# First feed-forward part: the reciprocal of the root moved ahead of three of the four sums of x

### What does this kernel compute?

```python
def rms_norm(x, g):
    xf = x.astype(jnp.float32)
    y = xf * lax.rsqrt(jnp.mean(xf * xf, axis=-1, keepdims=True) + NORM_EPS)
    return (y * g.astype(jnp.float32)).astype(x.dtype)

def swiglu(x, w_in, w_out):
    g, u = jnp.split(x @ w_in, 2, axis=-1)
    return (jax.nn.silu(g) * u) @ w_out
...
    h = x
    for i in range(DEPTH):
        h = h + 0.5 * swiglu(rms_norm(h, ffn1_norm[i]), ffn1_w_in[i], ffn1_w_out[i])
        ...
```

### What does the change do?

T1 no longer stands ahead of the reciprocal. In the first feed-forward part VectorE now does: T0, reciprocal, g and u of the first pair, the first product, T1, g and u of the second pair, T2, the second product, T3. In all five parts, the gate g is multiplied with `rstd` ahead of u in the first plain pairs (four pairs in the first part, two in the others), and a wait holds the product back until u is written. No work is added or removed, but for that wait.

```diff
@@ -1033,12 +1033,15 @@
         def take_gate(j, p):
+            gate_first = isinstance(j, int) and j < 2 * PLAIN_FIRST[i]
             dve.wait_ge(unit_used, j * 2 + (U.base + 2))
-            if is_plain(j):
+            if is_plain(j) and not gate_first:
                 dve.tensor_tensor(u_bank(p)[:], u_bank(p)[:], rstd[:], ALU.mult)
             if not isinstance(j, int) or j:
                 dve.wait_ge(taken, j * 2 + U.rbase)
             dve.tensor_tensor(gbuf[:], g_bank(p)[:], rstd[:], ALU.mult).then_inc(taken, 1)
+            if gate_first:
+                dve_chain(dve, dve.tensor_tensor(u_bank(p)[:], u_bank(p)[:], rstd[:], ALU.mult))
@@ -1068,10 +1071,14 @@
         n0 = pair_at(at, 0)
-        for j in range(n0):
-            take_gate(j, j % 2)
-            dve_x_sum(dve, i, gain, 2 + j)
-            product(j, j % 2)
+        if i == 0:
+            take_gate(0, 0)
+            product(0, 0)
+            dve_x_sum(dve, i, gain, 1)
+            take_gate(1, 1)
+            dve_x_sum(dve, i, gain, 2)
+            product(1, 1)
+            dve_x_sum(dve, i, gain, 3)
@@ -3284,7 +3291,6 @@
         dve_x_sum(dve, 0, gain_of("ffn1_norm", 0), 0)
-        dve_x_sum(dve, 0, gain_of("ffn1_norm", 0), 1)
         dve_norm_rstd(dve, 0)
         dve_ffn(dve, 0, gain_of("ffn1_norm", 0))
```

### What does the profiler show before the change?

One profiled execution on the slowest core, in us unless ns is written; L12 is line 12 of the kernel. 1 busy time (PEld: TensorE's weight loads), 2 busy tenths in 40 slices (PEclk: granted clock), 3 DMA queues, 4 the chain that ended last, 5 costly groups with the idle time before them and its releaser, 6 DMA issues.

```text
span 2834.5 us, 45729 instructions
## 1 busy us (share of the span) xinstructions
PE 2801.3 (99%) x16460; PEld 2399.2 (85%) x16460; DVE 1652.0 (58%) x2696; ACT 1346.6 (48%) x2076; POOL 1570.8 (55%) x872
## 2 busy tenths in 40 slices
PE   7999999999999999999999999999999999999999
PEld 6998877899889998888999886765688888799987
DVE  6777147577616774135777416589788363467730
ACT  5554256555525554243555333566444344455531
POOL 5775445677546774443777443158633373377743
PEclk9999999999999999999999999999999999999999
DMA  3223322222332233332223332112222242122332
GB/s 136 104 104 113 104 82 82 90 104 104 104 102 92 104 107 106 99 110 84 90 104 122 99 105 71 48 50 67 82 75 75 97 148 75 52 93 109 111 102 76
DMA packets 80684, 267.89 MB, mean 95 GB/s; under 512 B 11168, under 2 KB 13216, under 8 KB 80560
## 3 DMA queue, kind: packets, MB, share of 16 engines
q1 hardware_dynamic: 77904, 262.01, 27.7%
q10 hardware_dynamic: 2656, 4.26, 0.5%
HBM read 263.09 MB, written 2.10 MB: 94 GB/s over the span
## 4 chain that ended last, share of the span: by engine, by line
PE 93%; DVE 4%; ACT 2%; issue 1%; DMA 0%; POOL 0%; ACTq 0%; SPq 0%; DVEq 0%
PE bank L460 17%; PE bank L461 17%; PE bank L462 17%; PE bank L701 10%; PE bank L703 10%; PE bank L702 10%; PE bank L532 1%; PE bank L534 1%; PE bank L533 1%; PE bank L1620 1%; PE bank L2032 1%; PE bank L2894 1%; PE bank L2630 0%; PE bank L2041 0%; PE bank L2610 0%
## 5 line engine op out<-in xcount | busy, mean ns | idle before, releaser
L448 POOL TENSOR_TENSOR w_lo<-w_stage,w_hi 128x1024 fp32r<-128x1024 f32 (+1 forms) x228 | 533.8, 2347 | 729.8 <-ACT w_hi L424 729.3
L424 ACT ACTIVATE w_hi<-w_stage 128x1024 fp32r<-128x1024 f32 (+1 forms) x412 | 421.1, 1027 | 367.9 <-PE bank L462 301.1
L788 POOL TENSOR_TENSOR w_lo<-w_stage,w_hi 128x1024 fp32r<-128x1024 f32 (+1 forms) x176 | 327.2, 1859 | 201.8 <-ACT w_hi L424 201.8
L460 PE MATMUL bank<-xg_hi,w_hi 128*128 128x512 f32 x976 | 395.9, 406 | 7.9 <-DVE h_raw L1048 6.4
L455 POOL TENSOR_TENSOR w_lo<-w_stage,w_hi 128x1024 fp32r<-128x1024 f32 (+1 forms) x96 | 235.9, 2462 | 263.4 <-ACT w_hi L424 218.9
L461 PE MATMUL bank<-xg_lo,w_hi 128*128 128x512 f32 x976 | 381.1, 390 | 0.0
L462 PE MATMUL bank<-xg_hi,w_lo 128*128 128x512 f32 x976 | 381.0, 390 | 0.0
L460 PE MATMUL bank<-h_hi,w_hi 128*128 128x512 f32 x880 | 342.3, 389 | 0.0
L461 PE MATMUL bank<-h_lo,w_hi 128*128 128x512 f32 x880 | 342.3, 389 | 0.0
L462 PE MATMUL bank<-h_hi,w_lo 128*128 128x512 f32 x880 | 342.3, 389 | 0.0
L703 PE MATMUL bank<-xg_hi,w_lo 128*128 128x256 f32 x1056 | 299.2, 283 | 0.0
(11 more groups left out here) (526 smaller groups left out, 6610.5 us busy)
## 6 DMA issues: line engine op xcount, KB each, us to landing
w_stage<-w_up SPq DMA_DIRECT2D x220, 512.0 KB, 4.2
w_stage<-w_down SPq DMA_DIRECT2D x80, 512.0 KB, 3.5
w_stage<-merge SPq DMA_DIRECT2D x36, 512.0 KB, 3.4
w_stage<-w_down SPq DMA_DIRECT2D x40, 384.0 KB, 3.1
w_stage<-hg_qfg SPq DMA_DIRECT2D x12, 512.0 KB, 3.4
w_stage<-rec_r SPq DMA_DIRECT2D x8, 512.0 KB, 3.4
w_stage<-rec_y SPq DMA_DIRECT2D x8, 512.0 KB, 3.5
w_stage<-rec_out SPq DMA_DIRECT2D x8, 512.0 KB, 3.4
```

The lines of the kernel that those rows point to most:

```text
L424: act.activation(w_hi[:, r, 0:w], w_stage[:, r, 0:w], ACT.Copy).then_inc(w_hi_ready, 1)
L448: pool.tensor_tensor(w_lo[:, r, 0:w], w_stage[:, r, 0:w], f32(w_hi[:, r, 0:w]), ALU.subtract).then_inc(w_lo_ready, 1)
L460: pe.matmul(out, w_hi[:, r, c], hi, start=start, stop=False)
L788: pool.tensor_tensor(w_lo[:, r, cs], w_stage[:, r, cs], f32(w_hi[:, r, cs]), ALU.subtract).then_inc(w_lo_ready, 1)
```

### What were the times without the change?

| | before |
|---|---|
| median of 3 runs | 2835.97 us (2835.58 to 2836.41) |
| the profiled execution | 2836.24 us, span 2834.5 us |
| TensorE busy | 2801.3 us, 99% of the span |
| VectorE busy | 1652.0 us, 58% |
| ScalarE busy | 1346.6 us, 48% |
| GpSimd busy | 1570.8 us, 55% |
| granted TensorE clock, mean | 0.999 |

### What happened to the run time?

The edit hardly moved the run time (-0.18%).

| | before | after |
|---|---|---|
| median of 20 runs | 2835.82 us (2831.21 to 2838.28) | 2830.24 us (2827.08 to 2837.86) |
| ratio after to before | | 0.9982 (0.9976 to 0.9989) |
| the profiled execution | 2836.24 us, span 2834.5 us | 2830.06 us, span 2828.3 us |
| mean granted clock of the profiled execution | 0.999 | 0.999 |

The change makes the kernel faster by 0.18%, about 5.1 us of 2835.8, with an interval of 3.1 to 6.8 us. Both kernels scatter over several microseconds, and the time goes with the granted clock of the execution: after the change the executions lie near 2827.4 us at a mean clock of 1.0, near 2830.1 at 0.999 and near 2832.6 at 0.998, with a single one at 2837.9 and 0.996.

The account below looks back on a forecast made before the run. The prediction took TensorE to bound the kernel, standing still once where the change acts. 6.1 us of its wait and 1.6 us of clock sum to 7.7 us won: 2828.3 us, range 2827.0 to 2830.6.

Parts of the forecast that it names:

- the wait to be removed: TensorE's stop after its first four units, 6.45 us until 42.71, would shrink to about 0.35 us: 6.1 us won.
- The wait that is left: TensorE's stop ahead of its restart after the change, released by VectorE's first product: about 0.35 us.
- The chain in front of it: Reciprocal from about 31.1 to 34.5 us; then gate, silu and product, some 0.7 us each, end at about 36.6.
- The clock term: Behind TensorE's long wait, 3.39 us of matmuls at clock 0.54 would take 1.83 at full clock: 1.6 us more.
- GpSimd's slack: GpSimd's chain of splits would end at 63.1 us, TensorE asks for it at 64.1: 1 us to spare.
- the rival: Moved sums slowed by two splits of 2.4 us; GpSimd ends near 68, TensorE waits 4 us: 2832.3 us; within 0.2%: 0.13.
- The gate ahead of u: Gate multiplied ahead of u in the later parts: touches no visible wait of TensorE, worth nothing.

### Why the direction was right and the size was not

The prediction was 2828.3 us, 7.7 us faster: 6.1 us of TensorE's wait and 1.6 us of its clock. Measured was a ratio of 0.9982, 5.1 us (3.1 to 6.8). That is 0.18%, just short of the gain of over 0.2% to which the prediction gave 0.85. T0 to T3 are the four sums of parts of x that VectorE makes; GpSimd's splits are its subtractions that make the low parts of the weights.

- **Main cause of the gain: the reciprocal no longer waits for T1, whose operations stood behind GpSimd's splits.** With the sums alone moved (T1 from ahead of the reciprocal to behind the first product, T2 and T3 after it) the kernel reached 0.9983 (0.9974 to 0.9992) of the time before, the whole change 0.9982, and the other order of gate and u alone 1.0004. T1's own work is four operations of 0.4 us; ahead of the reciprocal they took 5.9 to 8.0 us, since each one that met a split of GpSimd lasted up to 2.6 us, to the split's end. With T1 left in its place and two of the splits held until it was done, the kernel took 0.9990 (0.9981 to 0.9999) of the time before and TensorE's wait was 2.35 us. The Trainium skill, SBUF — State Buffer, section "Who interferes with whom", has it that a VectorE instruction with two SBUF inputs contends with a GpSimd instruction that reads SBUF, and that the order of issue decides who is blocked. The traces agree: 0.4 us against 2.6 us for the same operation, while the reciprocal, with one input, takes 3.33 to 3.35 us in every trace, splits beside it or not.
- **The step that failed: the wait to be removed.** The prediction took the 6.45 us that TensorE stood still in one profile as what every execution pays. That execution had T1's last operation start 0.15 us behind a third split, which cost it 2.6 us where 0.4 is its own time. In three other traces with T1 ahead of the reciprocal and TensorE idle behind it the wait was 3.87 us (the same kernel again), 4.36 (only the gate moved ahead of u) and 4.17 (GpSimd's third split held until T1 was done). With the third split held in every execution the kernel took 1.0002 (0.9993 to 1.0011) of the time before, and a third meeting in each execution of the kernel before would have made that 0.9991: it isn't what every execution has. A wait of some 4.1 us, the mean of the three traces, less the 1.02 that is left gives 3.1 us, not the 6.1 of the prediction.
- **Where the wait shrank.** From the repeat of the kernel before to the kernel after the change the wait shrank by 2.85 us. Measured against the end of TensorE's first four units the reciprocal starts 2.0 us earlier (32.43 us with the units done at 35.10, against 30.65 with 35.31). The path from the start of the reciprocal to TensorE's restart shrank from 6.54 to 5.68 us, as T2 no longer stands ahead of the first product and the gate comes before u.
- **The wait that is left** was forecast at 0.35 us and was 1.02. The first four units were done 0.95 us earlier than in the profile before (35.31 us, not 36.26), while the product that ends the wait came only 0.4 us earlier than forecast (36.2, not 36.6). The chain in front of it was read well: the reciprocal began at 30.65 us (forecast about 31.1).
- **The clock term, 1.6 us, held in the traces.** The prediction had the long wait bring a stretch at half clock behind it, and the short one none. In each of five traces with a wait of 2.35 to 6.45 us the granted clock fell to half (1.2 GHz) at about 39 us, for 1.5 to 1.7 us lost in busy time; in the three with a wait of 1.02 us, of 0.90, or with the wait filled with matmuls, it stayed at 2.4 GHz there. The Trainium skill, TensorE: Matmul & The Clock Gate, section "What's actually happening", says that the gate follows how busy the engine has lately been; at this place the eight traces agree. It isn't every execution: two of 65 later executions of the kernel before have a mean clock of 1.0, too high for even one stretch of 3.4 us at half clock.
- **The sum with the right wait** is 3.1 + 1.6 = 4.7 us, inside the measured 3.1 to 6.8. The traces leave little room for another term: the span, less TensorE's restart, less what was lost in busy time to half clock there and later, is 2789.6 to 2790.7 us in all eight traces.
- **GpSimd's slack** was forecast at 1 us and was 1.3: its chain ended at 62.61 us, the block that needs it began at 63.91. T1 in its new place met one split (3.81 us for four operations) and that reached no wait of TensorE; the rival, in which the moved sums cost 4 us there, didn't come about.
- **The gate ahead of u** was forecast as worth nothing in the later parts; alone it measured 1.0004 (0.9995 to 1.0013). In the first part it shortens the path from reciprocal to restart from 6.21 to 5.68 us (with the sums alone moved, and with the whole change), once T2 no longer stands in front of the product. The prediction counted this in, and it is the smaller share of the gain.

What stays open: the rate at which T1 meets a third split in the kernel before, and so the exact mean of its wait. That it is the exception rests on one of four traces in which that split was free, on an interval that would not show it in half of the executions, and on the clocks listed with the times.

### What carries over to other kernels?

Before a wait seen in one trace is booked as a gain, look at what makes it long. Where VectorE operations with two SBUF inputs run beside GpSimd, their length depends on who started first by tenths of a microsecond, and the same wait can be 3.9 us in the next execution; price it with the operations' own length and count the collisions as a range. A wait of TensorE can cost more than its length: in this kernel the clock behind it fell to half in all five traces with a wait of 2.35 to 6.45 us, at about 1.6 us each.

### What did the runs show of the hardware that I had not expected?

- A VectorE operation that has to wait for GpSimd slips in between two back-to-back splits, one operation for each split: in the repeat of the kernel before, T1's first operation ran from 26.59 us for 2.59 us, the second from 29.10 for 2.6, each to the end of one split.
- TensorE's clock falls to half also where the trace has no idle time. In the trace of the changed kernel it did so at 2255 us for 3.4 us, with TensorE busy for 10.00 of the 10.00 us ahead of it; but the last 3.9 us of that were the 32 matmuls of one output column each. In four of the seven other traces it fell behind the same 32 matmuls too, at about 2256 to 2261 us; in the remaining three (both profiles of the kernel before, and the one with two splits held) it did not. In three of the four it fell again at about 2423 to 2428 us, about 1 us behind 16 more matmuls of one column, and in the trace with two splits held at 1755 us for 10.2 us, with TensorE busy for 4.54 of the 5.00 us ahead. These stretches came with and without a wait at the front, cost 1.7 us for each 3.4 us, and fit the steps of 2.4 to 2.7 us between the levels of measured time only in part. That the one-column matmuls bring them is not shown, as no run left them out.
